# Norm factors from a reciprocal square root table and a Newton step, in a hybrid decoder step on one Trainium2 core

**Profile.** The page is one execution under the profiler, slowest core; times in us unless marked ns, Lnnn a source line. Parts: engine busy times, 40 slices in busy tenths (PEclk is TensorE's granted clock), DMA queues, the critical chain, the costliest instruction groups (busy, mean ns, idle before and its releaser), DMA issues.

```text
span 1093.3 us, 16031 instructions
## 1 busy us (share of the span) xinstructions
PE 1070.6 (98%) x5803; PEld 921.3 (84%) x5803; DVE 883.8 (81%) x1258; ACT 660.3 (60%) x831; POOL 45.0 (4%) x58
## 2 busy tenths in 40 slices
PE   9998999999999998999999999999999999999996
PEld 8887999999999887778888888888888888878686
DVE  5897666566678898259989899899998999999785
ACT  2204344344454114158888888887888888887674
POOL 1000000000000000000000010000000001003000
PEclk9999999999999999999999999999999999999999
DMA  8432645645544433239999999999999999999921
GB/s 337 153 148 79 230 155 178 251 155 187 195 159 155 139 117 138 87 133 391 358 368 399 366 390 358 370 403 357 390 377 355 399 370 383 372 371 390 381 82 40
DMA packets 24196, 291.48 MB, mean 267 GB/s; under 512 B 3160, under 2 KB 3192, under 8 KB 7376
## 3 DMA queue, kind: packets, MB, share of 16 engines
q1 hardware_dynamic: 21040, 280.32, 67.1%
q0 software_dynamic: 3104, 10.46, 2.7%
HBM read 283.98 MB, written 6.79 MB: 266 GB/s over the span
## 4 chain that ended last, share of the span: by engine, by line
PE 94%; DVE 2%; ACT 2%; DMA 1%; issue 1%; POOL 0%; DVEq 0%; ACTq 0%; POOLq 0%
PE bank L712 18%; PE bank L666 16%; PE bank L670 15%; PE bank L669 15%; PE bank L736 7%; PE bank L739 7%; PE bank L740 7%; PE bank L752 2%; DMA ring<-wstream 1%; PE bank L610 1%; PE bank L594 1%; PE bank L575 1%; DVE wlo L1291 0%; PE bank L774 0%; ACT whi L902 0%
## 5 line engine op out<-in xcount | busy, mean ns | idle before, releaser
L1291 DVE TENSOR_TENSOR wlo<-ring,whi 128x1024 fp32r<-128x1024 f32 x384 | 460.5, 1221 | 50.9 <-ACT whi L902 44.0
L902 ACT ACTIVATE whi<-ring 128x1024 fp32r<-128x1024 f32 x384 | 404.8, 1060 | 86.7 <-PE bank L666 72.4
L666 PE MATMUL bank<-whi,gh_hi 128*128 128x512 f32 x512 | 204.6, 400 | 0.2
L670 PE MATMUL bank<-whi,gh_lo 128*128 128x512 f32 x512 | 199.8, 390 | 0.0
L669 PE MATMUL bank<-wlo,gh_hi 128*128 128x512 f32 x512 | 199.5, 390 | 0.0
L736 PE MATMUL bank<-gh_hi,whi 128*128 128x264 f32 x480 | 138.2, 288 | 0.0
L739 PE MATMUL bank<-gh_lo,whi 128*128 128x264 f32 x480 | 136.0, 283 | 0.0
L740 PE MATMUL bank<-gh_hi,wlo 128*128 128x264 f32 x480 | 135.9, 283 | 0.0
L666 PEld LDWEIGHTS bank<-whi,gh_hi 128*128 128x128 f32 x512 | 96.1, 188 | 22.6 <-DVE wlo L1291 4.3
L670 PEld LDWEIGHTS bank<-whi,gh_lo 128*128 128x128 f32 x512 | 96.1, 188 | 20.9
L669 PEld LDWEIGHTS bank<-wlo,gh_hi 128*128 128x128 f32 x512 | 96.3, 188 | 18.4
(11 more groups left out here) (266 smaller groups left out, 1322.1 us busy)
## 6 DMA issues: line engine op xcount, KB each, us to landing
ring<-wstream SPq DMA_DIRECT2D x130, 2048.0 KB, 8.8
y_rows<-work POOLq DMA_DIRECT2D x7, 512.0 KB, 8.0
ring<-wstream SPq DMA_DIRECT2D x1, 1536.0 KB, 10.3
h<-x_in SPq DMA_DIRECT2D x2, 528.0 KB, 4.2
y_out<-work SPq DMA_DIRECT2D x2, 528.0 KB, 3.0
par<-par_in SPq DMA_DIRECT2D x2, 494.5 KB, 7.6
c_sample<-xc POOLq DMA_DIRECT2D x2, 372.0 KB, 3.7
stc<-state_in SPq DMA_DIRECT2D x2, 360.0 KB, 9.5
```

The costliest lines, as they stand in the source:

```text
L666: mm = pe.matmul(out[:, :], xh, whi[:, pos, cols_], start=(k == 0), stop=False)
L670: mm = pe.matmul(out[:, :], xl, whi[:, pos, cols_], start=False, stop=(k == last))
L902: nc.scalar.activation(whi[:, q % SPLITS, :], quarter_at(q), ACT.Copy).then_inc(S["hi"], 1)
L1291: v.tensor_tensor(wlo[:, q % SPLITS, :], quarter_at(q), whi[:, q % SPLITS, :].bitcast(F32), ALU.subtract).then_inc(S["lo"], 1)
```

**Old kernel.**

- median of three runs: 1095.04 us (1094.65 to 1095.24)
- span of the profiled execution, first to last instruction: 1093.3 us
- the median less that span: 1.74 us
- TensorE busy: 1070.6 us, 98%
- VectorE busy: 883.8 us, 81%
- ScalarE busy: 660.3 us, 60%
- granted TensorE clock, mean: 0.998
- data moved: 291.48 MB, mean 267 GB/s

**Task.**

```python
def rmsnorm(x, g):
    y = xf * lax.rsqrt(jnp.mean(xf * xf, axis=-1, keepdims=True) + EPS)
    return (y * g).astype(x.dtype)

def hybrid_layer(...):
    z = rmsnorm(h, g_mix) @ w_in
    ...                                  # mixers A (384), B (256) and C (384 channels)
    v = layernorm(zb[..., D_B:], g_ln_b, b_ln_b)
    ...
    y_c = silu(layernorm(conv_c + b_conv_c, g_ln_c, b_ln_c))
    y = concatenate([rmsnorm(y_a, ...), rmsnorm(y_b, ...), rmsnorm(y_c, ...)])
    h = h + y @ w_o
    h = h + ffn(rmsnorm(h, g_ffn))       # layer 0 dense SwiGLU, layer 1 top 2 of 8 experts
    h = h + sigmoid(rmsnorm(h, g_ple) @ w_ple_gate) * (p_i @ w_ple_proj)
```

**Modification.** The square root and the reciprocal of sixteen norm factors are replaced. ScalarE reads a first guess r of 1 / sqrt(m + eps) from the table of Abs_reciprocal_sqrt, waits for it on a semaphore of its own (`guessed`), and squares it with a scale of sqrt(0.5), which gives r*r/2 in the buffer that is to hold the factor. VectorE then does the Newton step in two linked instructions: (m + EPS) * (r*r/2), with m read from the PSUM bank, and (1.5 - that) * r. Two of the Squares wait in addition until their buffer is free. The warm activations for Sqrt's table load the new function's table instead. Layer 1's second root stays a plain one, so a warm Sqrt is added in layer 1 behind group 2's guess. Group 1's mean goes to bank 7 in place of bank 5, and TensorE's wait for `root_v` ahead of it goes away.

```diff
+GROUP_BANKS = (4, 7, 6)
+        guessed = sem("reciprocal_root_guessed")
...
-                    average(bank[4 + g], d, [sq[:, c, :] for c in rows], S["y_ms"])
+                    average(bank[GROUP_BANKS[g]], d, [sq[:, c, :] for c in rows], S["y_ms"])
                 group_norm(0, D_A, range(CA))
-                pe.wait_ge(S["root_v"], 2)
                 group_norm(1, D_B, range(CA, CA + CB))
...
+            guesses = [0]
+            def guess_of(src, dst, half, ready, signal, free=None):
+                act.wait_ge(*ready)
+                nc.scalar.activation(dst, src[:, 0:T], ACT.Abs_reciprocal_sqrt, bias=eps[:, :]).then_inc(guessed, 1)
+                guesses[0] += 1
+                act.wait_ge(guessed, guesses[0])
+                if free:
+                    act.wait_ge(*free)
+                nc.scalar.activation(half[:, :], dst, ACT.Square, scale=0.5 ** 0.5).then_inc(signal, 1)
...
-            nc.scalar.activation(warm[:, 0:1], eps[:, :], ACT.Sqrt)
+            nc.scalar.activation(warm[:, 0:1], eps[:, :], ACT.Abs_reciprocal_sqrt)
...
-                root_of(bank[4], root[:, :], (S["ms"], 1), S["root"])
+                guess_of(bank[4], root[:, :], rstd, (S["ms"], 1), S["root"])
...
-                root_of(bank[5], root[:, :], (S["variance"], 1), S["root_v"])
+                guess_of(bank[5], root[:, :], rstd2, (S["variance"], 1), S["root_v"])
...
-                root_of(bank[5], root[:, :], (S["variance"], 2), S["root_v"])
+                guess_of(bank[5], root[:, :], rstd, (S["variance"], 2), S["root_v"])
                 square_rows(1, (S["y_b"], 1))
                 for g in range(2):
-                    root_of(bank[4 + g], sig[:, g, :], (S["y_ms"], g + 1), S["y_root"])
+                    guess_of(bank[GROUP_BANKS[g]], sig[:, g, :], (rstd2, rstd)[g], (S["y_ms"], g + 1), S["y_root"],
+                             (S["scaled"], 2) if g else None)
                 nc.scalar.activation(warm[:, 0:1], eps[:, :], ACT.Silu)
...
                 square_rows(2, (S["y_c"], CC))
-                nc.scalar.activation(warm[:, 0:1], eps[:, :], ACT.Sqrt)
-                root_of(bank[6], root[:, :], (S["y_ms"], 3), S["y_root"])
+                nc.scalar.activation(warm[:, 0:1], eps[:, :], ACT.Abs_reciprocal_sqrt)
+                guess_of(bank[GROUP_BANKS[2]], root[:, :], rstd2, (S["y_ms"], 3), S["y_root"], (S["y_normed"], CA))
+                if l:
+                    nc.scalar.activation(warm[:, 0:1], eps[:, :], ACT.Sqrt)
                 for k in range(BANKS, KD):
                     embedding_rows(l, k)
...
-            def reciprocal_root(ready, dst=rstd, src=root[:, :]):
+            def reciprocal_root(ready, src, dst=rstd, guess=root[:, :]):
                 dve.wait_ge(*ready)
-                link(nc.vector.reciprocal(dst[:, :], src))
+                link(nc.vector.scalar_tensor_tensor(dst[:, :], src[:, 0:T], EPS, dst[:, :], ALU.add, ALU.mult))
+                link(nc.vector.scalar_tensor_tensor(dst[:, :], dst[:, :], 1.5, guess, ALU.subtract, ALU.mult, reverse0=True))
```

More of the change, by code:

```diff
@@ L1092, in _ @@
                 if l == 0:
-                    root_of(bank[4], root[:, :], (S["ms"], 2), S["root"])
+                    guess_of(bank[4], root[:, :], rstd, (S["ms"], 2), S["root"])
                     for half, (ff, down, hid) in enumerate((("ff", "down", "hid"), ("ff2", "down2", "hid2"))):
@@ L1142, in _ @@
                         nc.scalar.activation(sq[:, k, :], h[:, k, :], ACT.Square).then_inc(S["sq_ple"], 1)
-                root_of(bank[4], root[:, :], (S["ms"], 3), S["root"])
+                guess_of(bank[4], root[:, :], rstd, (S["ms"], 3), S["root"])
                 done = L[l + 1]["sq_mix"] if l + 1 < DEPTH else S["y_fin_sq"]
@@ L1161, in _ @@
                 nc.scalar.activation(sq[:, KD - 1, :], h[:, KD - 1, :], ACT.Square).then_inc(done, 1)
-            root_of(bank[4], root[:, :], (F["ms_fin"], 1), F["root_fin"])
+            guess_of(bank[4], root[:, :], rstd, (F["ms_fin"], 1), F["root_fin"])
             final_rows(KD - 2)
@@ L1437, in _ @@
                 link(nc.vector.tensor_copy(xc[:, :, :, 0:TAPS_C - 1], stc[:, :, :, :]))
-                reciprocal_root((S["root"], 1))
+                reciprocal_root((S["root"], 1), bank[4])
                 wc = cols(l, "w_conv_c").rearrange("p (c k) -> p c k", k=TAPS_C)
@@ L1523, in _ @@
                     if c == 0:
-                        reciprocal_root((S["root_v"], 1), rstd2)
+                        reciprocal_root((S["root_v"], 1), bank[5], rstd2)
                         dve.wait_ge(S["centred"], 1)
@@ L1575, in _ @@
                                         ALU.mult).then_inc(S["y_b"], 1)
-                reciprocal_root((S["root_v"], 2))
+                reciprocal_root((S["root_v"], 2), bank[5])
                 dve.wait_ge(S["centred"], 2)
@@ L1593, in _ @@
                 for g in range(2):
-                    reciprocal_root((S["y_root"], g + 1), *groups[g][1:])
+                    reciprocal_root((S["y_root"], g + 1), bank[GROUP_BANKS[g]], *groups[g][1:])
                     normed_rows(g)
                 dve.wait_ge(S["y_normed"], CA)
-                reciprocal_root((S["y_root"], 3), *groups[2][1:])
+                reciprocal_root((S["y_root"], 3), bank[GROUP_BANKS[2]], *groups[2][1:])
                 dve.wait_ge(S["y_c"], CC)
@@ L1619, in _ @@
                 if l == 0:
-                    reciprocal_root((S["root"], 2))
+                    reciprocal_root((S["root"], 2), bank[4])
                 if l == 0:
@@ L1704, in _ @@
                     done_lo[0] = AHEAD
-                reciprocal_root((S["root"], 3))
+                reciprocal_root((S["root"], 3), bank[4])
                 def gate_out(k):
@@ L1729, in _ @@
                         nc.vector.tensor_tensor(h[:, k, :], h[:, k, :], pp[:, k, :], ALU.add).then_inc(S["y_fin_h"], 1)
-            reciprocal_root((F["root_fin"], 1))
+            reciprocal_root((F["root_fin"], 1), bank[4])
             dve.wait_ge(L[DEPTH - 1]["y_fin_h"], KD)
```

**Forecast.** TensorE, busy 98% of the span, was taken to bound the kernel, with ScalarE carrying its waits at the output norms. Squares +2.04, table load +1.51 and end -0.27 gave +3.28 us on 1095.04: 1098.3 us, range 1095.4 to 1099.1.

**After the run.** The edit hardly moved the run time (+0.33%).

The changed kernel took 1098.18 us, the median of 20 runs (1096.37 to 1103.95), against 1095.0 us for 20 runs of the kernel before (1093.31 to 1098.83): ratio 1.0033, 95% interval 1.0023 to 1.0044. That is 0.3% slower, 3.2 us between the medians, where 1098.3 us and +3.28 us were forecast. The profiled execution took 1096.72 us with a span of 1095.1 us, 1.8 us over the span of before. So the median came out as forecast, and the profile shows less than the forecast; both have to be explained. In part the match of the median is luck, as the part on the prediction says.

The account below looks back on a forecast made before the run.

Parts of the forecast that it names:

- What bounds the kernel: Whole span: TensorE is busy 98%, so VectorE's 12 us saving counts for nothing at fifteen of sixteen sites.
- The Square at each guess: Output norms: the added ScalarE Square costs 0.51 us at two places per layer on the chain, +2.04 us in all.
- The free buffer: Output norms: group 1's Square also waits until the scaled rows are done, at no cost, with 0.4 us to spare.
- The table load: Layer 1's output norms: the added warm Sqrt, ahead of the bank-freeing copy, costs +1.51 us, all on the chain.
- Rival C: Table switches: one costs more than its profile row, 1.4 us more, giving 1099.7 us; chance 0.06.
- The dropped wait: Group 1's mean: dropping TensorE's wait for the variance's second root gains nothing, and the mean starts at the same time.
- The Newton instructions: Sixteen norm sites: two VectorE instructions of 0.49 us each replace a 1.80 us reciprocal, 1.06 us in place of 1.84.
- the end: Last chain of mean, root, reciprocal and product rows: the product rows start earlier, -0.27 us (-0.5 to +0.1).
- The tell-tales: Changed profile: TensorE's waits for squares about 5.2 us, for copies 4.3 us; first routing product some 3.6 us later.
- B: Rival, late in the experts: a weight load that has landed takes up 2.2 us of the delay, 1096.1 us; chance 0.21.
- D: Rival, convolution stretches and weight splits: VectorE's queue sets TensorE's pace, 0.78 us gained per site, so faster; chance 0.07.
- E: Rival, at every guess: the new table lacks Square, so extra loads cost 6.4 us more, 1104.7 us; chance 0.04.

Follow-up runs that it names:

- e2: The changed kernel without a Square on ScalarE, VectorE making three linked instructions in place of two: 1096.31 us, ratio 1.0013 to the kernel before.
- e1: The changed kernel with layer 1's warm Sqrt behind the four copies that free the banks, not ahead of them: 1095.05 us, ratio 1.0007 to the kernel before.
- e11: e5 with a warm Exp, and so a table load, ahead of the four copies in both layers: 1098.22 us, ratio 1.0036 to the kernel before.
- e3: The changed kernel with TensorE's wait for `root_v` put back ahead of group 1's mean, which stays in bank 7: 1098.24 us in one execution.
- e6: The changed kernel itself, run again without any edit: 1097.19 us, ratio 1.0020 to the kernel before.
- e7: The kernel before with eight constant 128x128 matmuls on TensorE behind the routing, just ahead of the experts: 1096.62 us, ratio 1.0011 to the kernel before.
- e9: The kernel before, unchanged, run for a second profile: 1095.37 us.
- e10: The kernel before, unchanged, run for a third profile: 1094.63 us.
- e5: The changed kernel with the edits of both e1 and e2: 1094.29 us, ratio 0.9989 to the kernel before.
- e8: e5 with constant matmuls filling TensorE's three waits in each layer's output norms: 1094.18 us, ratio 0.9995 to the kernel before.

**Why the prediction was right, step by step.**

- *What bounds the kernel.* Right. VectorE lost 13.9 us of work and nothing of it shows at fifteen of the sixteen sites (the stretches of 322.5 and 538.6 us are unchanged), while 3.3 us on ScalarE set the result, 1.81 by e2 and 1.52 by e1.
- *The Square at each guess.* Right in place, high in size. Predicted 0.51 us at four places, 2.04 in all; e2 took back 1.81. The step that failed is the gap: 0.09 us was read from copies out of PSUM, but a Square starts 0.02 to 0.03 us behind its guess (91.86 to 91.89 above). The two in each layer that lie off the chain cost nothing, as said: e2 removed them too, and gave back no more than the four.
- *The free buffer.* Right: group 1's Square starts 0.03 us behind its guess, with no wait for the scaled rows.
- *The table load.* Right: 1.51 predicted, 1.52 measured by e1. Rival C, a dearer switch, is excluded by e1 and e11.
- *The dropped wait.* Wrong by a little: costed at nothing, it gave 0.06 to 0.07 us in each layer (e3), and so the statement that group 1's mean would start at the same time was wrong too. "Met long ago" was taken for "free".
- *The Newton instructions.* At the lower bound, not at the value taken: 0.43 us, also out of PSUM, in place of 0.49. With the smaller gap the end gained 0.44 us in place of 0.27.
- *The sum.* +3.28 predicted, +2.76 by the stages (0.85 + 2.35 - 0.44). The terms are off by -0.23 (the Squares), +0.01 (the load), -0.13 (the wait) and -0.17 (the end). The difference of the medians was 3.2 us in the first comparison and 2.2 in the second; both intervals (2.5 to 4.8 and 1.2 to 3.2 us) hold 2.76. That the first median fell on 1098.2 is in part luck: nine of those twenty executions had a mean clock of 0.997 and a median of 1096.82 us (eight such in e6: 1096.55), and the eleven with a lower clock lift the median by 1.4 us. It is not evidence for the last half microsecond of the sum.
- *The tell-tales.* The waits came out at 4.9 and 4.1 us for the 5.2 and 4.3 foretold, with 2.8 us in layer 1 for 2.9; one load more, in layer 1. Layer 1's output projection came 3.2 us later than before (437.73 for 434.51) where 3.6 was said of the routing behind it, and the last mean 2.3 us later (1085.05 for 1082.79), with the late stretch 0.89 us shorter.
- *Rivals.* B fell by e7, e9 and e10: the late stretch scatters, and later starts don't shorten it. C fell by e1 and e11. D fell: the convolution stretch of layer 1 and the splits lie in the 322.52 us and 538.6 us that didn't change, and no wait of TensorE names L1424 or L1425. E fell: no load stands ahead of any Square.

**What to carry to other kernels.**

An instruction made cheaper on an engine that nobody waits for is worth nothing, and here the instruction that paid for it on another engine cost its full length wherever that engine hands the work on; so first follow the chain, and put the added work on the engine with the slack (e2) or behind the instruction that frees the next one (e1). A table load took 1.5 us with its warm activation, and e1 shows that it can stand behind the work that frees the next engine, as long as it is ahead of its next use. For effects of a few tenths of a per cent, measure short stages between events of the chain, which here repeat within 0.02 us, and take a second profile of the kernel before: one profile's late stretch was over a microsecond off.

**What the runs showed of the hardware.**

In five of the thirteen profiles the granted clock of TensorE stood at half its level for a few microseconds in mid-kernel (twice in e5), each time soon after TensorE had started again from an idle time: behind the output norms of layer 1 in e3 and e6, both with the changed norms and their 2.8 us wait; behind the short matmuls of the routing and a wait of 0.85 us in e5, e7 and e9; late in the experts in e5, behind a wait of 2.5 us for split weights. The same idle times stand in other profiles without a fall. Where the same work is found at full clock beside it, a fall cost 1.62 to 1.69 us. It belongs to the kernel before as well (e9). In every profile the clock also falls behind the last mean, where TensorE has nothing left to do; so the mean is 0.997 or 0.998 without a fall, 0.996 with one and 0.995 with two.

Whether the changed kernel draws a fall more often, as its longer wait suggests, stays open: 11 of 20 executions in its first series and 3 of 11 in e6 were under a mean clock of 0.997, 7 of 11 in e2, 5 of 11 in e5, and 16 of 33 of the kernel before beside e5 to e8. What made the clocks of 0.991 to 0.995 in the first series stays open too. By an estimate the lowest, 0.991 and 1103.95 us, would be about four falls: half the clock over the stretch of e9's row above is 0.0016 of a span, and four times 1.65 us over 1096.8 is 1103.4. No such execution was profiled.
